# Two transformer-like blocks on one core: filter sums two tiles at a time, half of a weight split moved to GpSimd, a norm sum moved inside a product

### What is the reference?

```python
def hyena_filters(L, p):
    ...
    h = h @ p["hy_w4"].astype(F32)                     # filter values, L taps
    ...
    h = h * jnp.exp(-t * deltas)
    h = h.reshape(L, HY_ORDER, HY_DIRS, HY_WIDTH)
    k_full = jnp.concatenate(                           # tap 0 of the backward direction is not used
        [h[:, :, 0], jnp.zeros((1, HY_ORDER, HY_WIDTH), F32), h[:0:-1, :, 1]], axis=0)
    return jnp.fft.rfft(k_full, axis=0)

def trunk_layer(x, ctx, mod_x, mod_c, p, layer_idx, update_ctx):
    ...
    hx = modulate(rmsnorm(x, p["norm_mix"]), sh_a, sc_a)
    hc = modulate(rmsnorm(ctx, p["norm_mix"]), csh_a, csc_a)
    q_x, k_x, v_x, hy_x = jnp.split(hx @ p["w_in"], cuts, axis=-1)
    k_c = heads_qk(hc @ w_k)
    ...
```

### What does the change do?

There are four parts. The backward direction's first tap is zeroed in the exponential, by a bias of -1000 in its row (an added column of `neg_taps`), in place of a memset on VectorE. The sums and differences of the filters are made for two tiles in one instruction each, after the four products of the two tiles; the wait for the first product ahead of the second goes. GpSimd makes the first half of k's low weights ahead of its context sums, VectorE only the second. And `norm_ctx`'s sum stands between the third and the fourth input tile of k's first products, not ahead of them.

```diff
--- before.py
+++ after.py
@@ -344,7 +344,7 @@
     arg = turns(odd, half, 4 * L)
     idft = (np.concatenate([np.cos(arg), -np.sin(arg)]) / L).astype(f32)
     times = np.linspace(0.0, 1.0, L, dtype=f32)[taps]
-    return {"dft_k": dft_k, "dft_z": dft_z_hi, "dft_z_lo": dft_z - dft_z_hi, "idft_y": idft, "neg_taps": np.ascontiguousarray(-times.reshape(NT, P).T)}
+    return {"dft_k": dft_k, "dft_z": dft_z_hi, "dft_z_lo": dft_z - dft_z_hi, "idft_y": idft, "neg_taps": np.concatenate([-times.reshape(NT, P).T, np.where(np.arange(P) == 0, -1000.0, 0.0)[:, None]], axis=1).astype(f32)}
 
 
 def two_blocks(nc, io, out_dram):
@@ -397,7 +397,7 @@
         stat = sb("softmax_stats", [P, 2, 16])
         refs = sb("hgrn_refs", [P, 4, 16])
         eps = sb("eps", [P, 1])
-        neg_taps = sb("neg_taps", [P, NT])
+        neg_taps = sb("neg_taps", [P, NT + 1])
         pool_note = sb("pool_note", [P, 1])
         mod_note = sb("mod_note", [P, 1])
         rstd = sb("rstd", [P, 512])
@@ -468,7 +468,7 @@
         sin_u, sin_n = tile(70), tile(71)
         hT = [tile(72), tile(73), tile(74)]
         dec = [tile(75), tile(76)]
-        hb = tile(77)
+        hb = tiles(72, 2)
         sq = [tile(78), tile(79)]
         hyt = [[tile(80), tile(81)], [tile(82), tile(12)]]
         cos, sin = tile(82), tile(83)
@@ -1074,8 +1074,7 @@
                 if n == 1:
                     all_modulation_columns()
 
-            norm_sum("norm_ctx", CTX)
-            first_products("k", "hx1", (hx1_hi, hx1_lo))
+            first_products("k", "hx1", (hx1_hi, hx1_lo), middle=lambda: norm_sum("norm_ctx", CTX), at=3)
             def token_product(name, t, op, hi, lo, w):
 
                 ps = begin(name)
@@ -1773,8 +1772,9 @@
                     if i >= 2:
 
                         evicted(act, f"h4_{(i - 2) // 8}_{T_ORDER[(i - 2) // 2 % 4]}_{d}")
+                    no_first_tap = {"bias": neg_taps[:, NT:NT + 1]} if (t, d) == (0, 1) else {}
                     A(dec[i % 2], delta[:, 512 * (2 * o + d):512 * (2 * o + d) + 512], ACT.Exp,
-                      scale=neg_taps[:, t:t + 1]).then_inc(sem("dec_ready"), 1)
+                      scale=neg_taps[:, t:t + 1], **no_first_tap).then_inc(sem("dec_ready"), 1)
 
             def spectrum_out(o, c, m):
 
@@ -2541,22 +2541,22 @@
             for o in range(2):
                 for i, t in enumerate(T_ORDER):
                     f_, b_ = f"h4_{o}_{t}_0", f"h4_{o}_{t}_1"
-                    pf, pd = Psum_f[o][:, t, :], Diff_f[o][:, t, :]
                     n = 2 * (NT * o + i)
                     ps = full(dve, f_)
                     dve.wait_ge(sem("dec_ready"), n + 1)
-                    V.tensor_tensor(pf, ps[:], dec[0], ALU.mult).then_inc(psum_free[jobs[f_] % 8], 1)
-                    evicted(dve, f_)
+                    free(V.tensor_tensor(Psum_f[o][:, t, :], ps[:], dec[0], ALU.mult), f_)
                     ps = full(dve, b_)
                     dve.wait_ge(sem("dec_ready"), n + 2)
-                    V.tensor_tensor(hb, ps[:], dec[1], ALU.mult).then_inc(psum_free[jobs[b_] % 8], 1)
-                    evicted(dve, b_)
-                    if t == 0:
-
-                        link(V.memset(hb[0:1, :], 0.0))
-                    link(V.tensor_tensor(pd, pf, hb, ALU.subtract))
-                    V.tensor_tensor(pf, pf, hb, ALU.add).then_inc(sem("filter_ready"), 1)
-                    dve.wait_ge(sem("filter_ready"), NT * o + i + 1)
+                    free(V.tensor_tensor(hb[:, i % 2, :], ps[:], dec[1], ALU.mult), b_)
+                    if i % 2:
+                        for t_ in T_ORDER[i - 1:i + 1]:
+                            for d in range(2):
+                                evicted(dve, f"h4_{o}_{t_}_{d}")
+                        two = slice(T_ORDER[i - 1], t + 1, 2)
+                        pf, pd = Psum_f[o][:, two, :], Diff_f[o][:, two, :]
+                        link(V.tensor_tensor(pd, pf, hb, ALU.subtract))
+                        V.tensor_tensor(pf, pf, hb, ALU.add).then_inc(sem("filter_ready"), 2)
+                        dve.wait_ge(sem("filter_ready"), NT * o + i + 1)
             ps = full(dve, "mods_1")
             evicted(dve, "mods_0")
             free(V.tensor_tensor(mod_row[0], mod_row[0], ps[:], ALU.add), "mods_1")
@@ -2577,7 +2577,7 @@
             normalise("norm_x", lambda k: xin[:, k, :], lambda k: gain_x[:, k:k + 1], lambda k: hx1[:, k, :])
             for pair in SPECTRA[1:3]:
                 spectrum_pair(*pair)
-            split_w("k", 0)
+            split_w("k", 0, (1,))
             spectrum_pair(*SPECTRA[3])
             low_inputs(range(4))
             for pair in SPECTRA[4:6]:
@@ -2594,6 +2594,7 @@
             link(V.tensor_scalar(lam[:, 2:3], lam[:, 3:4], -LAM_INIT, None, ALU.add))
             link(V.tensor_scalar(subln[:], pc("subln"), 1.0 - LAM_INIT, None, ALU.mult))
             loaded(dve, "rope")
+            dve.wait_ge(w_lo, 2 * split_no["k", 0] + 2)
             split_w("q", 0)
 
             def rope(c, dst, n):
@@ -3345,6 +3346,9 @@
                 for k in range(1, norms[name][1] - 1 + (name in ONE_SUM)):
                     add_square(name, k, width)
 
+            s, a, b = slab_halves("k", 0)[0]
+            pool.wait_ge(w_hi, 2 * split_no["k", 0] + 1)
+            G.tensor_tensor(W_lo[:, s, a:b], W[:, s, a:b], high_half("k", 0, 0).bitcast(F32), ALU.subtract).then_inc(w_lo, 1)
             add_squares("norm_ctx", CTX)
             done(pool, "KOim_1_1")
             for i in range(KD * len(SUMMED_MODS)):
```

### What does the profiler show before the change?

The page is one execution under the profiler, slowest core; times in us unless marked ns, Lnnn a source line. Parts: engine busy times, 40 slices in busy tenths (PEclk is TensorE's granted clock), DMA queues, the critical chain, the costliest instruction groups (busy, mean ns, idle before and its releaser), DMA issues.

```text
span 1657.3 us, 19004 instructions
## 1 busy us (share of the span) xinstructions
PE 1620.6 (98%) x7266; PEld 1271.6 (77%) x7266; DVE 977.1 (59%) x1411; ACT 683.9 (41%) x1064; POOL 153.7 (9%) x155
## 2 busy tenths in 40 slices
PE   7999999999999999999999999999999999999997
PEld 2588765677788888888888787688877888888885
DVE  6985687784544424435789498675434544435262
ACT  5521465323543213325653667964433322222131
POOL 0221000252000000004000000342001100000001
PEclk9999999999999999999999999999999999999999
DMA  9444124422332232223141021444310322223221
GB/s 310 175 156 137 56 59 153 153 80 85 91 101 90 77 127 84 83 94 134 51 177 65 37 77 39 162 150 153 102 51 30 124 80 82 93 102 101 101 101 51
DMA packets 112458, 172.85 MB, mean 104 GB/s; under 512 B 3836, under 2 KB 56636, under 8 KB 111997
## 3 DMA queue, kind: packets, MB, share of 16 engines
q1 hardware_dynamic: 108078, 157.01, 28.0%
q0 software_dynamic: 4304, 14.81, 2.7%
HBM read 167.49 MB, written 4.33 MB: 104 GB/s over the span
## 4 chain that ended last, share of the span: by engine, by line
PE 87%; DVE 8%; ACT 2%; issue 1%; DMA 1%; SPq 0%; DVEq 0%; ACTq 0%
PE bank L903 17%; PE bank L905 17%; PE bank L904 17%; PE bank L940 6%; PE bank L941 6%; PE bank L945 5%; PE bank L1222 2%; PE bank L1142 1%; PE bank L1154 1%; PE bank L1072 1%; PE bank L1352 1%; PE bank L1442 1%; PE bank L1417 1%; PE bank L1460 1%; PE bank L1600 1%
## 5 line engine op out<-in xcount | busy, mean ns | idle before, releaser
L3341 POOL TENSOR_TENSOR arena<-arena 128x512 f32<-128x512 f32 (+1 forms) x56 | 76.6, 1375 | 957.4 <-ACT arena L1705 953.9
L905 PE MATMUL bank<-hx_hi,weight_slots_lo 128*128 128x512 f32 x320 | 124.8, 390 | 0.0
L3296 DVE TENSOR_TENSOR weight_slots_lo<-weight_slots,weights_hi 128x2048 fp32r<-128x2048 f32 x30 | 67.4, 2288 | 95.4 <-ACT weights_hi L2407 95.4
L2407 ACT ACTIVATE weights_hi<-weight_slots 128x2048 fp32r<-128x2048 f32 x30 | 55.8, 1908 | 160.5 <-DMA weight_slots<-in_w_up 114.7
L1674 ACT ACTIVATE weights_hi<-weight_slots 128x2048 fp32r<-128x2048 f32 (+2 forms) x46 | 77.3, 1724 | 92.3 <-DMA weight_slots<-in_ffn_w_down 58.7
L904 PE MATMUL bank<-xn_lo,weights_hi 128*128 128x512 f32 x288 | 112.0, 389 | 0.0
L903 PE MATMUL bank<-sq_hi,weights_hi 128*128 128x512 f32 x256 | 99.6, 389 | 0.0
L904 PE MATMUL bank<-sq_lo,weights_hi 128*128 128x512 f32 x256 | 99.6, 389 | 0.0
L905 PE MATMUL bank<-sq_hi,weight_slots_lo 128*128 128x512 f32 x256 | 99.6, 389 | 0.0
L1660 ACT ACTIVATE arena<-bank 128x512 f32<-128x512 f32 (+2 forms) x99 | 49.0, 531 | 96.7 <-PE bank L905 47.3
L2448 DVE TENSOR_TENSOR weight_slots_lo<-weight_slots,weights_hi 128x2048 fp32r<-128x2048 f32 (+2 forms) x34 | 65.8, 1973 | 28.9 <-ACT weights_hi L1674 28.9
(11 more groups left out here) (476 smaller groups left out, 4080.6 us busy)
## 6 DMA issues: line engine op xcount, KB each, us to landing
weight_slots<-in_w_in SPq DMA_DIRECT2D x24, 1024.0 KB, 7.4
weight_slots<-in_ffn_w_up SPq DMA_DIRECT2D x22, 1024.0 KB, 7.1
weight_slots<-in_w_up SPq DMA_DIRECT2D x16, 1024.0 KB, 6.7
weight_slots<-in_w_down SPq DMA_DIRECT2D x16, 1024.0 KB, 6.2
weight_slots<-in_w_mod SPq DMA_DIRECT2D x14, 1024.0 KB, 9.6
arena<-in_w_mod POOLq DMA_DIRECT2D x32, 256.0 KB, 3.3
weight_slots<-in_w_out SPq DMA_DIRECT2D x8, 1024.0 KB, 8.3
weight_slots<-in_w_xkv SPq DMA_DIRECT2D x8, 1024.0 KB, 7.6
```

The lines of the kernel that those rows point to most:

```text
L905: return mm(ps, ll, rh, start=False, stop=stop)
L2407: A(W_hi[:, s % 2, a:b], W[:, s % 2, a:b], ACT.Copy).then_inc(w_hi, 1)
L3296: V.tensor_tensor(W_lo[:, s % 2, a:b], W[:, s % 2, a:b], W_hi[:, s % 2, a:b].bitcast(F32), ALU.subtract).then_inc(w_lo, 1)
L3341: G.tensor_tensor(acc, acc, sq[i % 2][:, 0:width], ALU.add).then_inc(sq_added, 1)
```

### How long did it take before?

| | |
|---|---|
| time, median of 3 runs | 1656.84 us (1656.8 to 1658.63) |
| the profiled execution: time / span | 1659.08 us / 1657.3 us |
| granted TensorE clock, mean | 0.995 |
| TensorE matmul busy | 1620.6 us (98%) |
| VectorE busy | 977.1 us (59%) |
| ScalarE busy | 683.9 us (41%) |
| GpSimd busy | 153.7 us (9%) |
| chain that ended last | TensorE 87%, VectorE 8%, ScalarE 2%, no wait shown 1%, DMA 1% |

### Faster or slower?

The kernel needs nearly the same time, 0.27% more.

The changed kernel took 1662.09 us (median of 14 runs, 1659.84 to 1664.65), the kernel before 1657.95 us (14 runs, 1656.68 to 1659.38): the ratio is 1.0027, 95% interval [1.002, 1.0033]. It is slower by 4.1 us. The profiled execution has a span of 1662.5 us at a mean granted clock of 0.992 (before: 1657.3 us, 0.995). The same work is done in it: TensorE is busy for 1623.2 us (1620.6 before), VectorE for 975.3 (977.1), GpSimd for 158.6 (153.7).

A forecast was written before the change was run, and what follows sets the result against it. The prediction took TensorE, busy for 98% of the span, to set the end. Its terms, -0.95 + 1.1 us, summed to near zero, giving 1656.5 us, range 1654.5 to 1658.4.

The forecast's parts named there:

- 0.95 us gained on VectorE: At k's low weights: VectorE ends about 0.95 us earlier, 0.6 us from the modulation included, freeing the bank for k's first product.
- 1.1 us paid for the context sum: Inside k's first products: the context sum, which had run in TensorE's wait, costs about 1.1 us.
- GpSimd's half at 4.76 us as off the path: At k's low weights: GpSimd takes one half in about 4.76 us, off the path.
- The rival that the prediction named: GpSimd's half, slowed to 7 us, delays k's fourth bank some 1.5 us: 1658.5 us; slower by over 0.2%, chance 0.05.
- the shorter filter sums at most 0.6 us: At the second modulation pair: TensorE gains at most about 0.6 us, then waits for the last weight half, landing at 44.1.

### Why was the prediction wrong?

The prediction was no change (1656.5 us, 1654.5 to 1658.4); the change made the kernel slower by 4.1 us, 1662.09 beside 1657.95, ratio 1.0027 [1.002, 1.0033]. By the prediction's own terms (0.95 us gained on VectorE, 1.1 us paid for the context sum) the sum was 1657.0 us on a start of 1656.84; it gives no reason for the 0.5 us from there to 1656.5.

**The main cause.** The subtraction that was moved to GpSimd and the one that stayed on VectorE, each 128x2048 with two operands in SBUF, did not run side by side: VectorE's, issued second, was held up until GpSimd's was done. In the changed kernel GpSimd's half ran from 60.68 to 65.21 us; VectorE's was issued at 62.44 and ended at 67.37, 4.93 us for an instruction of 2.29, and 2.16 us of them behind GpSimd's end. With GpSimd's half given back to VectorE and the rest of the change kept, the kernel took 1657.98 us, not 1662.09, beside 1657.34 before. With only that half moved, on the kernel before, it took 1660.72 us beside 1657.61. And with three memsets in its place, which kept GpSimd as busy but read nothing from SBUF, VectorE's half took 2.29 us and the kernel 1657.47 us. The Trainium skill, page "SBUF — State Buffer", section "Who interferes with whom", says that a VectorE instruction with two SBUF inputs contends with a GpSimd instruction that reads SBUF, not with one that only writes it. The traces agree: 4.93 us beside the subtraction, 2.29 us beside the memsets. The same section of the Trainium skill calls the ports that the two share an exclusive lock, and has the order of issue decide who is blocked. The traces agree for the order that ran here, GpSimd's subtraction 1.76 us ahead of VectorE's; no run here turns the order round.

**The step that failed.** The prediction took GpSimd's half at 4.76 us as off the path, and let VectorE's end about 0.95 us earlier, because it counted VectorE's half as long as before (half of 4.49 us) while GpSimd worked beside it. That overlap did not take place, and such a half saves VectorE no time: GpSimd's 4.53 us and VectorE's 2.2, one after the other, are longer than VectorE's two halves of together 4.49. VectorE ended its half at 67.37 us, not 63.66; 1.5 us of this came with a later start (told below), 2.2 us with the block. VectorE's sums behind it free the bank for k's first product, so the wait went straight to TensorE: in the profiles k began at 75.53 us, not 71.83, 2.2 us of it by this wait. The rival that the prediction named, a GpSimd half slowed to 7 us beside VectorE, had the contention but the wrong engine as its loser, and too small a price (1.5 us).

It could be read ahead of time. In the kernel before, VectorE's subtractions of k's low inputs, also two operands from SBUF, ran partly beside GpSimd's context sums. The timeline of GpSimd and VectorE, then VectorE's durations by tile (ns, min/median/max):

```profile
62.12 7.55 POOL L3341 TENSOR_TENSOR arena<-arena 128x256 f32<-128x256 f32 x6 [61.13 <-ACT arena L1705]
...
64.78 4.30 DVE L2462 SCALAR_TENSOR_TENSOR hx_lo<-arena,mod,hx_hi 128x512 fp32r<-128x512 f32 x4
...
71.40 2.73 DVE L2462 SCALAR_TENSOR_TENSOR hx_lo<-arena,mod,hx_hi 128x512 fp32r<-128x512 f32 x4
...
L2462 DVE SCALAR_TENSOR_TENSOR hx_lo<-arena,mod,hx_hi x8: 740/820/1214, 64.8 to 73.4; 128x512 fp32r<-128x512 f32 x8
```

0.74 us alone and up to 1.21 us beside GpSimd: 4.30 us for the first four, beside GpSimd's sums, and 2.73 us for the last four, behind them. The spectrum sums, which read one operand from PSUM, took 0.67 to 0.69 us in both places.

**The clock.** The prediction had no term for it. In the changed kernel's profile, TensorE waited 3.87 us for VectorE ahead of k, the granted clock fell to 0.50 (1.2 GHz), and k's first eight products stood 0.43 us apart, not 0.23: 8 x 0.2 = 1.6 us. With GpSimd's half alone, a wait of 2.10 us for the context sums was followed by the same fall; with the half given back, a wait of 1.64 us was not. So the longer wait cost twice in these traces, in itself and at half clock behind it, and that would make the loss larger than VectorE's 2.2 us; the two weren't parted by a run of their own, so how much of the 4.1 us is the clock's stays open.

**The filters.** The prediction gave the shorter filter sums at most 0.6 us, since TensorE would then wait for the last load of modulation weights. That held: by themselves the shorter sums brought k's first product from 71.83 to 71.56 us, and the time to 1657.03 beside 1657.61, ratio 1.0 [0.9991, 1.0009]. What was missed is that TensorE, early at the modulation, can lose its clock while it waits there: in the changed kernel's profile the second slab's 16 products took 3.38 us, not 1.8, and all behind them came 1.5 us later. It happened there in that execution. With the filter part alone the clock fell at the first of the two modulation pairs instead, and the lost time was made good, since the last load landed at about 44.1 us all the same; with the memsets, a wait of 1.60 us at the second pair left it at full clock. How often it happens in the timed runs isn't known, and a run meant to fill the wait with work (1663.92 us) had no wait left at that place to fill.

**The context sum.** Moved inside k's first products, it was priced at 1.1 us, and measured at 0.9 us there; alone it moved the median by 0.5 us, ratio 1.0005 [0.9996, 1.0014].

The parts one by one (filters, GpSimd's half, context sum) give -0.6, +3.1 and +0.5 us, together 3.0, the whole change 4.1; with an interval of about 1.5 us either way on each part, these runs can't tell whether something is left over.

### What carries over to other kernels?

Before an elementwise operation is split between VectorE and GpSimd, look at what each reads: if both read two operands from SBUF, as here, VectorE's can be held up until GpSimd's is done, and GpSimd needs longer (4.53 us here for what VectorE does in 2.29). What was left of GpSimd's instruction when VectorE's was issued, 2.77 us, was added to VectorE's. Give GpSimd such work where VectorE is idle or reads one operand from PSUM (0.68 us here with and without GpSimd), or leave it on VectorE. In a trace, such a block shows as a longer busy time, not as a wait, so compare one shape's durations with and without a neighbour (740 against 1210 ns) before the price is put down.

### What did the runs show of the hardware that had not been expected?

- A blocked VectorE instruction shows its wait as its own duration: 4.93 us in the changed kernel and in the run with GpSimd's half alone, 2.29 us beside GpSimd's memsets.
- TensorE's granted clock was at half behind waits of 1.96 and 3.87 us in the changed kernel, 2.61 us with the filters alone, 2.10 us with GpSimd's half alone and, from about 1 us into the products behind it, 2.05 us in the change without GpSimd's half; it stayed full behind 1.60 and 1.79 us with the memsets and 1.83 us with the moved context sum alone.
- A stretch at half clock may cost nothing: with the filters alone, 16 products took 3.46 us, not 1.92, and the last slab of the next pair began at about 44.7 us as before, since its load landed at about 44.1 us in both.
